# A LayerNorm taken tile by tile and a residual taken in two column halves, with holding products on TensorE

### What is the reference?

```python
h = rmsnorm(x, norm1_g);  z = h @ w_in          # 512 x 1024 @ 1024 x 1536
y_ssm  = s5_mixer(z[..., :512], ...)            # y = gelu(y); y = y * sigmoid(y @ glu_w + glu_b)
# conformer branch, on value v and gate g, 512 channels
h  = causal_depthwise_conv(v * sigmoid(g), conv_w) + conv_b          # 31 taps
mu = mean(h);  var = mean(square(h - mu))                            # over the 512 channels
y_conv = silu((h - mu) * rsqrt(var + EPS) * ln_g + ln_b)
x = x + concat([y_ssm, y_conv]) @ w_out
# PEER: queries of rmsnorm(x), 8 heads, top 16 of 128 x 128 experts, each one row of u_tab and v_tab
q  = rmsnorm(x, norm2_g) @ w_q;  scores, two top-16 lists, top 16 of their sums -> eid
x  = x + sum_k softmax(sc)_k * gelu(xn . u_tab[eid_k]) * v_tab[eid_k]
out = rmsnorm(x, final_g)
```

### Which lines change?

The bias leaves the sum that the mean is taken of: TensorE adds it to the mean as four products of a broadcast `vec` column, and each reduced tile is added as it comes, in the order `TILES_SUMMED`. VectorE adds the bias, subtracts the mean, squares, and sums the squares over the four tiles, so that the variance needs one product instead of four. The four gate products `ys` go to GpSimd, each after its sigmoid. `keep_clock` puts products of `ident` and `keyT` into a bank that nobody reads, at three places. `project` works in two column halves in two banks, 256 columns wide; each half of `x2` is added, turned and scaled by itself, and the first queries take the chunks of the first half before those of the second. The load of `wq[2]` starts after the third reduced tile instead of the summed one.

```diff
 REG_C = 21600
-SUM_AT = 3
+SUM_AT = 6
+BY_HALF = (0, 1, 4, 5, 2, 3, 6, 7)
 SHIFTS = 2 * SUB - HALF_SUB - 1
 LAG_BANKS = (6, 7, 4, 5)
 SUMS_AT = (3, 4, 5)
 TILES = (0, 2, 1, 3)
+X2_BANKS, X2T_BANKS = (4, 2), (6, 3)
+XH = BANK // 2
+TILES_SUMMED = (2, 0, 1, 3)
 TABLES_AFTER = {2: (4, 5), 1: (6, 7)}
 
-VAR_AFTER = 0
+MEAN_AFTER, VAR_AFTER = 0, 1
 SHARE = WIDTH // 2
+HOLDS = (5, 4, 3)
...
             tt(cprod[3], *taps_of(3), ALU.mult).then_inc(cprod_pool, 1)
 
+            pool.wait_ge(y_out, 1)
+            for a in range(CT):
+                pool.wait_ge(gsig_done, a + 1)
+                tt(ys[:, a], yT[:, a], y_sig[:, a], ALU.mult).then_inc(ys_done, 1)
...
             act.activation(warm[:], epsc[:], ACT.Sqrt)
 
-            act.wait_ge(cen_done, 1)
-            act.activation(cv_sq[:], cv[:], ACT.Square).then_inc(cvsq_done, 1)
...
+            def keep_clock(n):
+
+                for _ in range(n):
+                    pe.matmul(PS[:, 5, 0:2 * KEYS], ident[:], keyT[:].rearrange("p i n -> p (i n)"), start=True,
+                              stop=True)
...
+            pe.wait_ge(misc_in, 64)
+            keep_clock(HOLDS[0])
             state_outputs(0)
             state_outputs(1).then_inc(y_done, 1)
-
-            pe.wait_ge(misc_in, 64)
+            keep_clock(HOLDS[1])
+
             pe.wait_ge(y_out, 1)
             pe.wait_ge(z_read, 3)
             for a in range(CT):
                 pe.matmul(PS[:, 3, a * OWN:(a + 1) * OWN], bd[:, a, :], yT[:, a, :], start=True, stop=True
                           ).then_inc(gate_done, 1)
-            def project(lhs, w, start=False, stop=False):
+            def project(half, lhs, w, start=False, stop=False):
 
                 for h in range(2):
-                    mm = pe.matmul(PS[h * OWN:(h + 1) * OWN, 4, :], lhs, w[:, h * BANK:(h + 1) * BANK], start=start,
-                                   stop=stop)
+                    mm = pe.matmul(PS[h * OWN:(h + 1) * OWN, X2_BANKS[half], 0:XH], lhs,
+                                   w[:, h * BANK + half * XH:h * BANK + (half + 1) * XH], start=start, stop=stop)
                 return mm
 
-            def mean_of(x, col, done):
-
-                for a in range(CT):
-                    mm = pe.matmul(PS[:, 7, col:col + OWN], mean_w[:], x[:, a, :], start=(a == 0), stop=(a == CT - 1))
-                mm.then_inc(done, 1)
+            def mean_part(x, col, **flags):
+                return pe.matmul(PS[:, 7, col:col + OWN], mean_w[:], x, skip_group_check=True, **flags)
 
             pe.wait_ge(hc_done, 2)
-            pe.wait_ge(cv_done, 1)
-            mean_of(cv, 0, mean_done)
-            pe.wait_ge(ys_done, 1)
+            pe.wait_ge(const_ok, 7)
+            for a in range(CT):
+                mean_part(vec[:, V_CB + a:V_CB + a + 1].broadcast_to([P, OWN]), 0, start=(a == 0), stop=False)
+            for i in range(CT - 1):
+                pe.wait_ge(cv_done, i + 1)
+                mean_part(cv[:, TILES_SUMMED[i]], 0, start=False, stop=False)
+                if i == CT - 3:
+                    keep_clock(HOLDS[2])
             pe.wait_ge(wout_in[0], 16)
             for a in range(CT):
-                project(ys[:, a], wout[:, a], start=(a == 0))
+                pe.wait_ge(ys_done, a + 1)
+                for half in range(2):
+                    project(half, ys[:, a], wout[:, a], start=(a == 0))
+                if a == MEAN_AFTER:
+                    pe.wait_ge(cv_done, CT)
+                    mean_part(cv[:, TILES_SUMMED[CT - 1]], 0, start=False, stop=True).then_inc(mean_done, 1)
                 if a == VAR_AFTER:
-                    pe.wait_ge(cvsq_done, 1)
-                    mean_of(cv_sq, OWN, var_done)
+                    pe.wait_ge(sqsum_done, 1)
+                    mean_part(sq_sum, OWN, start=True, stop=True).then_inc(var_done, 1)
             pe.wait_ge(wout_in[1], 16)
-            for a in range(CT):
-                pe.wait_ge(yc_done, a + 1)
-                mm = project(yc[:, a], wout[:, CT + a], stop=(a == CT - 1))
-            mm.then_inc(wo_done, 1)
-
-            pe.wait_ge(x2_done, 1)
-            for j in range(CT):
-                mm = pe.transpose(PS[:, 6, j * P:(j + 1) * P], xr[:, j * P:(j + 1) * P], ident[:])
-            mm.then_inc(x2t_done, 1)
+            def x2_turned(half):
+
+                pe.wait_ge(x2_done, half + 1)
+                for j in range(2):
+                    at = half * XH + j * P
+                    mm = pe.transpose(PS[:, X2T_BANKS[half], j * P:(j + 1) * P], xr[:, at:at + P], ident[:])
+                mm.then_inc(x2t_done, 1)
+
+            for half in range(2):
+                for a in range(CT):
+                    pe.wait_ge(yc_done, a + 1)
+                    mm = project(half, yc[:, a], wout[:, CT + a], stop=(a == CT - 1))
+                    if half == 1 and a == 1:
+                        x2_turned(0)
+                mm.then_inc(wo_done, 1)
 
             def queries(hp):
                 if hp > 0:
                     pe.wait_ge(wq_in[hp], 16)
                 if hp >= 2:
                     pe.wait_ge(q_out, hp - 1)
-                for k in range(NC):
-                    if hp == 0 and k % CT == 0:
-                        pe.wait_ge(wq0_in[k // CT], 16)
-                        pe.wait_ge(x2t_out, k // CT + 1)
+                for n, k in enumerate(BY_HALF):
+                    if hp == 0 and n == 0:
+                        pe.wait_ge(wq0_in[0], 16)
+                        pe.wait_ge(wq0_in[1], 16)
+                        pe.wait_ge(x2t_out, 1)
+                    if hp == 0 and n == NC // 2:
+                        x2_turned(1)
+                        pe.wait_ge(x2t_out, 2)
                     for e in range(2):
                         mm = pe.matmul(PS[e * OWN:(e + 1) * OWN, hp % 2, 0:2 * P], x2T[:, k, :],
-                                       wq[hp][:, k, e * 2 * P:(e + 1) * 2 * P], start=(k == 0), stop=(k == NC - 1))
-                    if hp == 0 and k == SUM_AT:
+                                       wq[hp][:, k, e * 2 * P:(e + 1) * 2 * P], start=(n == 0), stop=(n == NC - 1))
+                    if hp == 0 and n == SUM_AT:
                         pe.wait_ge(ss2_done, 1)
                         pe.matmul(PS[:, 5, 0:1], dup_eye[:], ss2[:, 0:1], start=True, stop=True).then_inc(ssum_done, 1)
                 mm.then_inc(q_done, 1)
...
-            dve.tensor_reduce(cv[:, 2, :], cprod[2], AX_X, ALU.add)
+            dve.tensor_reduce(cv[:, 2, :], cprod[2], AX_X, ALU.add).then_inc(cv_done, 1)
             dve.wait_ge(cprod_pool, 1)
-            dve.tensor_reduce(cv[:, 0, :], cprod[0], AX_X, ALU.add)
+            dve.tensor_reduce(cv[:, 0, :], cprod[0], AX_X, ALU.add).then_inc(cv_done, 1)
             dve.wait_ge(cprod_act, 1)
-            step(dve.tensor_reduce(cv[:, 1, :], cprod[1], AX_X, ALU.add))
+            dve.tensor_reduce(cv[:, 1, :], cprod[1], AX_X, ALU.add).then_inc(cv_done, 1)
             dve.wait_ge(cprod_pool, 2)
-            step(dve.tensor_reduce(cv[:, 3, :], cprod[3], AX_X, ALU.add))
-            tt(cv[:], cv[:], vec[:, V_CB:V_CB + CT].rearrange("p (a o) -> p a o", o=1).broadcast_to([P, CT, OWN]),
-               ALU.add).then_inc(cv_done, 1)
-            dve.wait_ge(gsig_done, CT)
-            dve.wait_ge(y_out, 1)
-            tt(ys, yT, y_sig, ALU.mult).then_inc(ys_done, 1)
+            dve.tensor_reduce(cv[:, 3, :], cprod[3], AX_X, ALU.add).then_inc(cv_done, 1)
+            dve.wait_ge(cv_done, CT)
+            step(tt(cv_sq[:], cv[:], vec[:, V_CB:V_CB + CT].rearrange("p (a o) -> p a o", o=1).broadcast_to([P, CT, OWN]),
+                    ALU.add))
 
             def per_a(x):
                 return x.rearrange("p (o t) -> p o t", o=1).broadcast_to([P, CT, OWN])
 
             dve.wait_ge(mean_done, 1)
-            tt(cv[:], cv[:], per_a(PS[:, 7, 0:OWN]), ALU.subtract).then_inc(cen_done, 1)
+            step(tt(cv[:], cv_sq[:], per_a(PS[:, 7, 0:OWN]), ALU.subtract))
+            step(tt(cv_sq[:], cv[:], cv[:], ALU.mult))
+            dve.tensor_reduce(sq_sum, cv_sq[:].rearrange("p a t -> p t a"), AX_X, ALU.add).then_inc(sqsum_done, 1)
             dve.wait_ge(lnstd_done, 1)
             step(dve.reciprocal(ln_std[:], ln_std[:]))
-            dve.wait_ge(cvsq_done, 1)
-            dve.wait_ge(cen_done, 1)
             tt(cv[:], cv[:], per_a(ln_std[:]), ALU.mult).then_inc(hn_done, 1)
 
 
             dve.wait_ge(misc_in, 64)
-            dve.wait_ge(wo_done, 1)
-            tt(xr[:], PS[:, 4, :], xr[:], ALU.add).then_inc(x2_done, 1)
-            dve.wait_ge(x2t_done, 1)
-            for h in range(2):
-                mine = slice(h * CT, (h + 1) * CT)
-                tt(x2T[:, mine], PS[:, 6, :].rearrange("p (j h t) -> p h j t", j=CT, h=2)[:, h],
-                   vec[:, V_G2 + h * CT:V_G2 + (h + 1) * CT].rearrange("p (j o) -> p j o", o=1).broadcast_to([P, CT, OWN]),
-                   ALU.mult).then_inc(x2t_out, 1)
+            for half in range(2):
```

(20 more changed lines are left out.)

### What does the profiler show before the change?

How to read it: one execution, slowest core, us unless ns; L and a number is a source line. 1 busy time by engine, 2 the same in 40 slices (tenths; PEclk the granted TensorE clock), 3 DMA queues, 4 the chain that set the end, 5 groups by cost and what they waited for, 6 DMA issues and landing times.

```text
span 342.6 us, 3394 instructions; the slowest of 8 cores (334.9 to 342.6 us)
## 1 busy us (share of the span) xinstructions
PE 216.8 (63%) x1219; PEld 81.1 (24%) x1219; DVE 196.6 (57%) x466; ACT 72.0 (21%) x149; POOL 153.4 (45%) x155
## 2 busy tenths in 40 slices
PE   0999997962888806265655654646575545646593
PEld 0343676752525503121010110001110001000120
DVE  2596659999312847897355982533796524524301
ACT  3781354249441401120000200000110000000101
POOL 4000000007000278787787787777058777733200
PEclk9999999996589975858555555555555655655587
DMA  7997529599601099999999999999999999999941
GB/s 153 256 392 210 198 61 301 186 340 337 251 29 68 5 258 293 324 315 328 311 331 335 322 322 301 331 304 335 319 334 323 318 326 310 332 322 324 336 179 35
DMA packets 23535, 91.28 MB, mean 266 GB/s; under 512 B 2656, under 2 KB 2912, under 8 KB 22368
## 3 DMA queue, kind: packets, MB, share of 16 engines
q0 software_dynamic: 18432, 67.12, 60.6%
q1 hardware_dynamic: 5008, 23.83, 21.5%
q10 hardware_dynamic: 80, 0.13, 0.1%
HBM read 90.81 MB, written 0.26 MB: 266 GB/s over the span
## 4 chain that ended last, share of the span: by engine, by line
DMA 37%; PE 25%; POOL 16%; DVE 11%; issue 8%; ACT 2%; SPq 0%; POOLq 0%; DVEq 0%; ACTq 0%
DMA reg_c<-v_tab_in,eid 24%; DMA reg_c<-u_tab_in,eid 11%; PE PS L613 9%; POOL reg_c L399 9%; POOL reg_c L406 6%; PE PS L761 3%; PE PS L703 2%; PE PS L845 2%; DMA reg_a<-winu_in 2%; DVE reg_b L1082 1%; PE PS L649 1%; PE PS L802 1%; PE PS L768 1%; DVE topi L1085 1%; PE PS L707 1%
## 5 line engine op out<-in xcount | busy, mean ns | idle before, releaser
L845 PE MATMUL PS<-reg_c,reg_b 128*64 128x512 f32 x256 | 111.4, 975 | 74.0 <-DMA reg_c<-v_tab_in,eid 73.9
L1132 DVE SCALAR_TENSOR_TENSOR reg_c<-reg_c,xn 128x1024 f32<-128x1024 f32 x64 | 77.8, 1227 | 80.1 <-DMA reg_c<-u_tab_in,eid 80.1
L399 POOL DMA_INDIRECT reg_c<-u_tab_in,eid x64 | 72.4, 1131 | 62.8 <-DVE eid L1103 44.2
L406 POOL DMA_INDIRECT reg_c<-v_tab_in,eid x64 | 70.5, 1102 | 31.5 <-PE PS L845 15.9
L845 PEld LDWEIGHTS PS<-reg_c,reg_b 128*64 128x64 f32 x256 | 19.1, 193 | 166.9 <-DMA reg_c<-v_tab_in,eid 120.2
L546 ACT ACTIVATE gact<-dots 128x4 f32<-128x4 f32 x16 | 3.3, 205 | 171.3 <-DVEq L1167 171.3
L613 PE MATMUL PS<-reg_a 128*128 128x512 f32 x64 | 31.4, 642 | 9.3 <-DMA reg_a<-winu_in 9.3
L385 POOL TENSOR_TENSOR reg_c<-hc,vec 128x1024 f32<-128x1024 f32 x1 | 2.3, 2310 | 72.4 <-DVEq L1031 72.4
L613 PEld LDWEIGHTS PS<-reg_a 128*128 128x128 f32 x64 | 12.7, 206 | 24.4 <-issue 24.0
L812 PE MATMUL PS<-shift,q_sb 128*128 128x128 f32 x8 | 2.3, 375 | 21.3 <-ACT q_sb L531 21.3
L802 PE MATMUL PS<-reg_a,x2T 128*64 128x256 f32 x96 | 12.9, 429 | 0.0
(11 more groups left out here) (250 smaller groups left out, 268.3 us busy)
## 6 DMA issues: line engine op xcount, KB each, us to landing
reg_a<-wq_in SPq DMA_DIRECT2D x3, 2048.0 KB, 9.4
reg_a<-winc_in SPq DMA_DIRECT2D x2, 2048.0 KB, 11.5
reg_b<-wout_in SPq DMA_DIRECT2D x2, 2048.0 KB, 11.0
reg_a<-xw_in SPq DMA_DIRECT2D x8, 256.0 KB, 6.8
reg_a<-winu_in SPq DMA_DIRECT2D x8, 256.0 KB, 8.3
reg_c<-wq_in SPq DMA_DIRECT2D x2, 1024.0 KB, 8.8
reg_c<-u_tab_in,eid POOLq DMA_INDIRECT x64, 20.4
reg_c<-v_tab_in,eid POOLq DMA_INDIRECT x64, 22.9
```

Of the source, the lines that this page charges most:

```text
L399: pool.indirect_dma_start(uring[:, s, :], None, u_tab, bass.IndirectOffsetOnAxis(ap=eid[:, hp, k:k + 1], axis=0)).then_inc(u_full[s], 16)
L406: pool.indirect_dma_start(vring[:, s, :], None, v_tab, bass.IndirectOffsetOnAxis(ap=eid[:, hp, k:k + 1], axis=0)).then_inc(v_full[s], 16)
L845: mm = pe.matmul(PS[h * OWN:(h + 1) * OWN, 4, :], v_lhs[:, b % LHS_SLOTS, n % BATCH, :], vring[:, s, h * BANK:(h + 1) * BANK], start=False ...
L1132: ins = stt(uring[:, s, :], uring[:, s, :], 1.0, xn[:], ALU.mult, ALU.mult, accum_out=dots[:, hp, k:k + 1])
```

### How fast was the old version?

| what | value |
|---|---|
| median time of 3 runs | 346.01 us |
| time of the profiled execution | 344.41 us |
| span of its slowest core, which the rows show | 342.6 us |
| spans of the 8 cores | 334.9 to 342.6 us |
| TensorE matmul busy | 216.8 us (63%) |
| VectorE busy | 196.6 us (57%) |
| GpSimd busy | 153.4 us (45%) |
| ScalarE busy | 72.0 us (21%) |
| DMA | 91.28 MB, mean 266 GB/s |
| first indirect read of an expert row | at 117.19 us |

### What did the forecast say?

The prediction saw TensorE and VectorE taking turns, TensorE mostly at half clock. At full clock first queries end near 100.8 against 107.12, 6.3 us; 6 taken off 346.0 gives 340 us, 8 times in 10 between 337.5 and 344.

### Faster or slower?

Faster: a run takes 0.93% less time than it did.

The changed kernel takes 342.03 us (median of 13 runs, 341.44 to 353.57), the kernel before 345.71 us (median of 13 runs, 344.11 to 355.03). The ratio is 0.9907 with a 95% interval of 0.9881 to 0.9932: about 3.2 us less by the ratio and 3.7 by the medians, where 6 were forecast. That is 0.9% faster (by the interval 0.7 to 1.2%): inside the range of 337.5 to 344 us, and just short of the 1% that had been given the highest chance. In some executions the cores of one die take longer at a lower granted clock (0.81 on cores 6 and 7 of one chip, where the others showed 1.00), and the ratios leave these executions out. Of the four experiments made on that chip three are read from the traces of cores 0 to 5, and all four are compared with the kernel before by the mean span of cores 0 to 3.

The account below looks back on a forecast made before the run.

Parts of the forecast that it names:

- the 1% that had been given the highest chance: Whole kernel: faster by over 1% was given 0.76, within 1% 0.19, slower by over 1% 0.05.
- TensorE starts the gates when ScalarE's GELU ends: Ahead of the mean: gates start near 83.3 us, as GELU does not move, and take half of their 1.94 us.
- The mean comes hardly earlier than before: After gates, bias, tiles, holding products at 0.45 us each and one ys chunk, the mean stands near 88.5, against 88.97.
- Squares on VectorE and one product: After the mean: three VectorE operations of about 0.43 us and one product give the variance near 90.2, against 92.8.
- From the mean to the first queries it takes 12.3 us: Behind the mean: last ys chunks end near 92.0, half projections near 96.0, first queries near 100.8, against 107.12.
- The halves: At x2: first half added and turned under the projections, four query chunks start at once; counted as 1.5 us.
- What is won at the queries moves the end by as much: Expert table reads wait for queries and routing, so the gather stage and the end come earlier by as much.
- The strongest way to the other side: Around the mean: clock falls all the same, bias means and holding products cost double, mean about 93.7, kernel 347 us.

Follow-up runs that it names:

- the four experiments made on that chip: Changed kernel without holding products, without third group, with x2 whole; kernel before with two groups added: mean spans 334.0, 331.6, 333.6, 336.4 us, against 336.4 before.

### Why was the prediction right in its direction and too high in its size?

**The main cause of what was measured.** What is won is won behind the mean, above all by TensorE's full clock there (0 instead of 7.3 us at 1.2 GHz), which took the new order and the holding products together (products into a bank that nobody reads, which only keep TensorE busy); half of the forecast was lost chiefly ahead of the mean, where the clock fell on every core. Counted on each core from the copy of the convolution's input, the first queries come 2.8 us earlier on average (33.7 us before, 30.9 after). From there to the subtraction of the mean it takes 1.7 us more than before (15.6 to 17.3), from the mean to the queries 4.5 less (18.1 to 13.6). Behind the mean TensorE now runs at 2.4 GHz throughout, where it had run at 1.2 GHz for 7.3 us, and it has one chunk of the output projection less to do there. The runs split the 4.5 us: with the new order alone the second stretch took 16.4 us (1.7 less); with holding products, new variance and x2 whole, and the clock full throughout, 14.3 (2.1 less again, the price of the clock, as the new variance is worth 0.04 at that clock); with the column halves 13.6 (0.7 less). The kernel with the new order alone shows that price by itself: 14.7 and 14.8 us on the two cores with 0.9 us at 1.2 GHz, 16.4 to 18.0 on the six with 5.9 to 9.0. In the traces of the two slowest cores (18.2 and 13.6 us) 1.8 us are won up to the standard deviation, 2.2 from there to the first projection of `yc`, which before had to wait until TensorE had worked off three ys chunks, and 0.7 from there to the queries. Taken apart by the runs:

- The new order around the mean (bias and tiles as products one by one, ys chunks between, ys on GpSimd) gives nothing alone: 33.9 us, and 345.26 us for the kernel, ratio 0.9991. It loses 1.9 us ahead of the mean, where bias products and a ys chunk now stand in TensorE's queue at 1.2 GHz, and gains 1.7 behind.
- Two groups of holding products give nothing alone either: put into the kernel before they left it at 33.8 us, since TensorE went on to wait 2.5 to 2.9 us for VectorE's last reductions, and on all six cores read it was at 1.2 GHz when the mean was subtracted.
- Order and holding products work together: with the two, the new variance and x2 whole the queries come at 31.6 us, 2.1 earlier than before, and the new variance was worth 0.04 us at that clock. No run had the order and the holding products alone.
- The column halves are worth 0.7 to 0.8 us: with x2 put back whole the changed kernel is 0.8 us slower to the queries, 0.7 of it behind the mean.
- Without any holding product the rest of the change still brings the queries to 31.8 us. At this lower clock the new variance counts: where its step runs wholly at 1.2 GHz it takes 2.5 us instead of 3.7. So the parts do not add up, and what each is worth depends on the clock that the others leave.
- The holding products bring 0.9 us net (31.8 to 30.9), which one execution of each does not set apart from chance. They cut the time at 1.2 GHz from 16.6 to 5.6 us, and to 0 behind the mean, but their third group stands on the path to the mean: with it left out the way to the mean takes 15.3 us instead of 17.3, and the queries come 1.5 us earlier still.

**Step by step.**

- TensorE starts the gates when ScalarE's GELU ends, and gates, bias, tiles and the third group of holding products run at full clock: this failed, and it is the step that cost most. In each of the eight cores TensorE ran at 1.2 GHz somewhere ahead of the mean, for 3.4 to 10.3 us. On five cores the clock fell in a stall of TensorE within the state outputs or just after it (3.75 us long on the slowest core), so that the second group of holding products took 2.95 to 3.78 us instead of 1.99 and held the gates back by 0.3 to 1.6 us. On the three others the products were done early, TensorE waited for the GELU (for 2.0 to 3.1 us), and bias and third group, on one core the gates too, ran at half speed: there the mean came last, 18.6 to 19.9 us from the start. The prediction had seen the stall in the trace before, and had not carried it into the new schedule.
- The mean comes hardly earlier than before, by 0.5 us: it came 1.7 us later. A holding product takes 0.46 to 0.50 us at full clock, near the forecast (0.45), but 0.96 at half (2.87 for three); and the path through gates, bias and third group was priced at full clock alone. Where nearly all of it ran so, the sum was right: 15.5 us on the best core, against 15.1 forecast. Where the clock stayed full and the third group was left out, the mean came 1.5 us earlier than before (14.1 against 15.6).
- Squares on VectorE and one product bring the variance 2.1 us sooner after the mean: the time was nearly right (2.03 us from subtraction to standard deviation, against 3.81), the reason wrong. With ScalarE's square and four products put back, the step took 2.07 us, and the kernel's ratio was 0.9912 against 0.9907. What shortens it is TensorE's clock: at 1.2 GHz the ys chunk in front of the variance takes 1.98 us and the four products 1.97, at 2.4 GHz 1.08 and 1.10.
- From the mean to the first queries it takes 12.3 us: it is 13.6. The halves were counted as 1.5 us and measured 0.7: two turns lie in TensorE's queue, and it waits another 0.52 us for the second half of `x2T`.
- What is won at the queries moves the end by as much: broadly right. On average over the cores the first table read came 3.7 us earlier in the profiled executions (115.8 to 112.1), and the cores' spans ended 2.7 us earlier. From the queries to the first table read it took 10.0 us in both. Of the 3.7, 2.8 are made in the stage that the change touches; the other 0.9 was there at its entry, and the two traces do not say why. The stage of the table reads took 1.0 us longer (224.2 to 225.2); no run tells whether that is more than chance.
- The strongest way to the other side was a clock that falls all the same, with the mean 20.3 us from the start and 347 us for the kernel. The clock did fall on every core, and on one the mean came after 19.9 us, close to that price. The kernel was faster all the same, as the clock was back before the mean was subtracted, and 4.5 us were won behind it.

So the forecast of 6 us was about twice what came: 3.2 by the ratio. At the queries 6.3 us were forecast and 2.8 came: 2.2 us went with the late mean and 1.3 behind it, 0.8 of that in the halves. The two misses point the same way, so no error hid another there; that the whole kernel gained a little more than its queries is not explained.

### What carries over to other kernels?

Price a product that only keeps TensorE busy by where it stands: in a wait it is free at full clock, and if the clock has already fallen it takes twice as long and can outlast the wait (by 0.3 to 1.6 us here); between two products of the path it is paid in full, and leaving out one group of three was worth 1.5 us here. Look also for the wait that comes after it: two groups ahead of the gates brought nothing in the kernel before, where TensorE went on to wait 2.5 to 2.9 us for VectorE's reductions. When TensorE's clock is in doubt, work out the schedule at both clocks and on several cores, since a core that arrives early and one that arrives late lose the clock in different places. A rewrite that trades TensorE products against VectorE operations can be worth 1.3 us at 1.2 GHz and 0.04 at 2.4 GHz, so it and measures for the clock do not add up.

### What did the runs show of the hardware?

The granted clock was higher where TensorE had worked more. With 13.05 us of matmuls in the 16.8 us ahead of the mean it averaged 0.90 on the slowest core of the changed kernel; that of the kernel before had 6.07 us in 15.6 and 0.70. The Trainium skill, "TensorE: Matmul & The Clock Gate", section "What's actually happening", puts it as "the default state is throttled, and activity releases the throttle"; these two windows agree with it. But busy time alone does not decide: core 2 of the changed kernel had 16.26 us in 19.9 and 0.74, because the clock fell in one wait and TensorE then worked long at half speed. Nor does the length of a stop: after a stall of 2.65 us on core 0 of the changed kernel the holding products ran mostly at 1.2 GHz (2.95 us for four), and after one of 3.20 us on core 1 of the kernel without the third group they ran at 2.4 GHz (1.99 us).

TensorE also stops where it waits for nothing that the profile shows, and it does so at a place in the program, not in time. Here are the stalls on core 6 of the kernel before, and those on core 7 of the changed one, with five holding products (ten records) inserted between:

```profile
72.44 0.43 PE L722 MATMUL PS<-reg_c 128*32 128x64 f32 x16 [1.13 <-issue]
...
73.28 1.76 PE L732 MATMUL PS<-reg_c 128*32 128x64 f32 x109
...
78.91 0.53 PE L732 MATMUL PS<-reg_c 128*32 128x64 f32 x19 [3.88 <-issue]
```

```profile
73.25 0.43 PE L731 MATMUL PS<-reg_c 128*32 128x64 f32 x16 [2.23 <-issue]
73.61 0.44 PE L762 MATMUL PS<-shift,reg_b 128*128 128x128 f32 x2
73.89 0.27 PE L763 MATMUL PS<-shift,reg_b 128*128 128x128 f32 x1
73.99 2.32 PE L748 MATMUL PS<-keyT,shift 128*128 128x256 f32 x10
76.25 1.64 PE L741 MATMUL PS<-reg_c 128*32 128x64 f32 x99
```

Between the two stalls lie 16 + 2 + 1 + 109 = 128 matmul records before and 16 + 2 + 1 + 10 + 99 = 128 after, with as many weight loads: 256 counted instructions in both. With ten records inserted the stall comes ten records sooner in the state outputs: 29 of their records are left behind it, where 19 were. The second stall lasted 3.88 us before and 3.75 after, with the DMA share at 1.03 and 0.96; over the cores of both kernels it lay between 0.5 and 6.3 us. The Trainium skill, "Runtime: NRT & Kernel Launch", section "Instruction fetch mechanics", says that instructions are refilled in blocks of 256 and that crossing a block's border is mostly hidden. The count of the trace agrees. If these stalls are such crossings, they were not hidden here, while DMA traffic filled the engines. By the count that is likely, but it is not shown: no run moved the border by itself or took the traffic away.
